# Final normalisation of a two-block transformer kernel: output tiles turned to tokens in rows by TensorE, and two attention steps exchanged

## What was changed

The last multiplication works on tokens in rows. TensorE transposes the 32 blocks of 128x128 of x (already times the gain) into eight PSUM banks: 16 blocks (tiles 0 to 3) right after the last gate product, 4 more (tile 4) before the column sums, and 12 (tiles 5 to 7) after them. The sum of squares is taken as columns (128 tokens by 4) instead of a full 128x512 bank, so Ln and Exp work on 128x4. VectorE and ScalarE then evict four banks each, with the factor as a scalar of each partition; the first bank of VectorE has been copied to SBUF earlier, to free it for the column sums. The gain of tile 7 moves from ScalarE to VectorE. The products of ones beside the sums are gone, GpSimd has no part in the last multiplication, and the output has tokens in rows with 2 KB in each partition per store, as before. In the attention, VectorE, ScalarE and TensorE meet S00.8 ahead of S01.10 in the plan; only VectorE has work in both.

```diff
--- before.py
+++ after.py
@@ -62,7 +62,7 @@
     (206, 0, 1): "N3", (206, 0, 3): "N4", (206, 1, 3): "N5", (206, 1, 5): "N6",
     (208, 2): "P0 S01.1 S00.1", (208, 4): "S01.2", (209, 1): "S01.3", (209, 4): "S00.2",
     (210, 0, 1): "S01.4", (210, 0, 3): "S00.3", (210, 0, 7): "S00.4",
-    (210, 1, 3): "S01.5 S00.5 S01.6 S01.7 S00.6 S01.8", (210, 1, 5): "S01.9 S00.7", (210, 1, 7): "S01.10 S00.8",
+    (210, 1, 3): "S01.5 S00.5 S01.6 S01.7 S00.6 S01.8", (210, 1, 5): "S01.9 S00.7", (210, 1, 7): "S00.8 S01.10",
     (212, 0): "S00.9 D1.s D1.0 S00.10", (212, 1): "D1.1 D1.2", (212, 3): "D1.3", (212, 4): "D1.4 D1.5", (212, 5): "D1.6",
     (213, 3): "D1.7 D1.8", (213, 5): "D1.9", (213, 7): "D1.10",
     (214, 0): "D1.11", (214, 1): "S20.0 S20.1", (214, 2): "D1.12 D1.13", (214, 5): "S20.2",
@@ -350,9 +350,16 @@
         for k in range(8):
             step("pgs", j, k, 304 + j)
         if j == 7:
-            step("sum", 0)
+            for i in range(4):
+                step("tr", i)
         step("pgev", j)
+    for i in range(4):
+        step("trb", 4, i)
+    step("sum", 0)
     step("sum", 1)
+    for i in range(4):
+        for k in range(5, 8):
+            step("trb", k, i)
     step("last")
     return plan
 
@@ -627,6 +634,7 @@
     s_back = [sem(f"s_back{i}") for i in range(2)]
     s_b8 = [sem(f"s_b8{i}") for i in range(2)]
     s_out = [sem(f"s_out{j}") for j in range(8)]
+    tr_p = sig("s_tr_p", tr=lambda i: [i], trb=lambda j, i: [(j, i)] if j == 7 else [])
     s_const = sem("s_const")
 
     xs_hi = sig("s_xs_hi", xs=lambda g, j: [(g, j)])
@@ -735,14 +743,14 @@
     ps_d = sig("s_ps_d", psplit=lambda k: [k])
     pp_p = sig("s_pp_p", pp=lambda j, k, u: [j] if k == 1 and j % 4 != 3 else [])
     pp_a = sig("s_pp_a", ppev=lambda j: [j])
-    pg_d = sig("s_pg_d", pgev=lambda j: [(j, "t"), (j, "m"), (j, "x")])
-    pg_a = sig("s_pg_a", pgev=lambda j: [(j, "sig")] + [(j, "sq"), (j, "x")])
+    pg_d = sig("s_pg_d", pgev=lambda j: [(j, "t")] + [("y", 0)] * (j == 7) + [(j, "m"), (j, "x")] + [(j, "g")] * (j == 7))
+    pg_a = sig("s_pg_a", pgev=lambda j: [(j, "sig"), (j, "sq")] + [(j, "x")] * (j < 7))
     pg_g = sig("s_pg_g", pgev=lambda j: [j] if 1 <= j < 7 else [])
     sum_p = sig("s_sum_p", sum=lambda i: ["sp"] if i else [])
-    end_a = sig("s_end_a", last=lambda: ["ln", "R"])
-    end_d = sig("s_end_d", last=lambda: [("x", j) for j in (0, 1, 3, 4, 6, 7)])
-    end_g = sig("s_end_g", last=lambda: [("x", j) for j in (2, 5)])
-    END_ORDER = (2, 0, 1, 3, 4, 5, 6, 7)
+    end_a = sig("s_end_a", last=lambda: ["ln", "R"] + [("y", i) for i in range(4)])
+    end_d = sig("s_end_d", last=lambda: [("y", i) for i in range(4)])
+    y0 = pp_[:, 0, :]
+    Y_BANKS = ((2, 3, 4, 5), (0, 1, 6, 7))
 
     def down_done(f, j):
 
@@ -825,11 +833,10 @@
                         copy(mv[own, :], mh[own, :]).then_inc(s_st[n, b], 16)
                         copy(mv[other, :], mh[own, :]).then_inc(s_st[n, b], 16)
             elif kind == "last":
-                for n, j in enumerate(END_ORDER):
-                    if n % 2:
-                        e.wait_ge(*(end_g if j in (2, 5) else end_d).at("x", j))
-                        e.dma_start(out[:, j, :], x[:, j, :]).then_inc(s_out[j], 16)
-                for j in END_ORDER:
+                for h, i in ((0, 0), (1, 0), (0, 1), (1, 1), (0, 2), (0, 3)):
+                    e.wait_ge(*(end_a if h else end_d).at("y", i))
+                    e.dma_start(out[:, i, h, :], pp_[:, 4 * h + i, :]).then_inc(s_out[4 * h + i], 16)
+                for j in range(8):
                     e.wait_ge(s_out[j], 16)
 
 
@@ -1170,16 +1177,21 @@
                     table[0] = NLE
                 e.wait_ge(*pg_d.at(j, "x"))
                 act(s, x[:, j, :], ACT.Square).then_inc(pg_a.sem, 1)
-                act(x[:, j, :], x[:, j, :], ACT.Copy, scale=col("gfin2", j)).then_inc(pg_a.sem, 1)
+                if j < 7:
+                    act(x[:, j, :], x[:, j, :], ACT.Copy, scale=col("gfin2", j)).then_inc(pg_a.sem, 1)
             elif kind == "last":
+                r1 = rc[:, 0:4]
                 e.wait_ge(*sum_p.at("sp"))
-                act(R1[:, :], bank(3), ACT.Ln, bias=eps6[:, 0:1], scale=1.0 / 1024).then_inc(end_a.sem, 1)
+                act(r1, bank(2)[:, 0:4], ACT.Ln, bias=eps6[:, 0:1], scale=1.0 / 1024).then_inc(end_a.sem, 1)
                 e.wait_ge(*end_a.at("ln"))
-                act(R1[:, :], R1[:, :], ACT.Exp, scale=-0.5).then_inc(end_a.sem, 1)
-                for n, j in enumerate(END_ORDER):
-                    if n % 2 == 0:
-                        e.wait_ge(*(end_g if j in (2, 5) else end_d).at("x", j))
-                        e.dma_start(out[:, j, :], x[:, j, :]).then_inc(s_out[j], 16)
+                act(r1, r1, ACT.Exp, scale=-0.5).then_inc(end_a.sem, 1)
+                e.wait_ge(*end_a.at("R"))
+                for i in range(4):
+                    e.wait_ge(*tr_p.at(7, i))
+                    act(pp_[:, 4 + i, :], bank(Y_BANKS[1][i]), ACT.Copy, scale=rc[:, i:i + 1]).then_inc(end_a.sem, 1)
+                for i in (2, 3):
+                    e.wait_ge(*end_a.at("y", i))
+                    e.dma_start(out[:, i, 1, :], pp_[:, 4 + i, :]).then_inc(s_out[4 + i], 16)
 
 
 
@@ -1614,16 +1626,28 @@
                     e.wait_ge(*pg_g.at(1))
                 b = j if j >= 6 else pair_banks("pg", j // 2)[j % 2]
                 mul(s, bank(b), R[:, :]).then_inc(pg_d.sem, 1)
+                if j == 7:
+                    e.wait_ge(*tr_p.at(0))
+                    e.tensor_copy(y0, bank(Y_BANKS[0][0])).then_inc(pg_d.sem, 1)
                 e.wait_ge(*pg_a.at(j, "sig"))
                 e.wait_ge(*pp_a.at(j))
                 mul(s, s, pp_[:, j, :]).then_inc(pg_d.sem, 1)
                 e.wait_ge(*pg_d.at(j, "m"))
                 e.tensor_tensor(x[:, j, :], x[:, j, :], s, ALU.add).then_inc(pg_d.sem, 1)
+                if j == 7:
+                    e.wait_ge(*pg_g.at(2))
+                    e.wait_ge(*pg_d.at(7, "x"))
+                    e.tensor_scalar(tml[:, 2, :], x[:, j, :], col("gfin2", j), None, ALU.mult).then_inc(pg_d.sem, 1)
             elif kind == "last":
-                for j in (0, 1, 3, 4, 6, 7):
+                for i in range(4):
                     e.wait_ge(*end_a.at("R"))
-                    e.wait_ge(*pg_a.at(j, "x"))
-                    mul(x[:, j, :], x[:, j, :], R1[:, :]).then_inc(end_d.sem, 1)
+                    src = bank(Y_BANKS[0][i])
+                    if i == 0:
+                        e.wait_ge(*pg_d.at("y", 0))
+                        src = y0
+                    else:
+                        e.wait_ge(*tr_p.at(i))
+                    e.tensor_scalar(pp_[:, i, :], src, rc[:, i:i + 1], None, ALU.mult).then_inc(end_d.sem, 1)
 
 
 
@@ -1787,11 +1811,6 @@
                     e.wait_ge(*pg_g.at(j - 1))
                 e.tensor_tensor(ssq[:, :], tml[:, 0, :] if j == 1 else ssq[:, :], tml[:, j % 6, :],
                                 ALU.add).then_inc(pg_g.sem, 1)
-            elif kind == "last":
-                for j in (2, 5):
-                    e.wait_ge(*end_a.at("R"))
-                    e.wait_ge(*pg_a.at(j, "x"))
-                    e.tensor_tensor(x[:, j, :], x[:, j, :], R1[:, :], ALU.mult).then_inc(end_g.sem, 1)
 
 
 
@@ -2273,13 +2292,38 @@
                     t.then_inc(s_unit, 1)
             elif kind == "sum":
                 i, = a
-                unread(bank(5), 6 if i else 4)
                 if i == 0:
+                    e.wait_ge(*pg_d.at("y", 0))
                     e.wait_ge(*pg_g.at(6))
-                    mm(bank(3), ones[:, :], ssq[:, :], True, False)
                 else:
                     e.wait_ge(*pg_a.at(7, "sq"))
-                    mm(bank(3), ones[:, :], tml[:, 1, :], False, True).then_inc(sum_p.sem, 1)
+                src = tml[:, 1, :] if i else ssq[:, :]
+                for n in range(4):
+                    t = mm(bank(2)[:, n:n + 1], src[:, 128 * n:128 * n + 128], ones[:, 0:1], (i, n) == (0, 0), i == 1, True)
+                if i:
+                    t.then_inc(sum_p.sem, 1)
+            elif kind == "tr":
+                i, = a
+                if i == 0:
+                    e.wait_ge(*pg_a.at(3, "x"))
+                    e.wait_ge(*pg_d.at(3, "t"))
+                for j in range(4):
+                    t = e.transpose(bank(Y_BANKS[0][i])[:, 128 * j:128 * j + 128], x[:, j, 128 * i:128 * i + 128],
+                                    ident[:, :])
+                t.then_inc(tr_p.sem, 1)
+            elif kind == "trb":
+                j, i = a
+                if j == 4 and i >= 2:
+                    e.wait_ge(*pg_d.at(4 + i, "t"))
+                elif j == 4 and i == 0:
+                    e.wait_ge(*pg_d.at(5, "t"))
+                if i == 0:
+                    e.wait_ge(*(pg_a.at(j, "x") if j < 7 else pg_d.at(7, "g")))
+                src = x[:, j, :] if j < 7 else tml[:, 2, :]
```

(8 more changed lines are left out.)

## What the kernel has to compute

```python
def rmsnorm_2(x, g):
    xf = x.astype(jnp.float32)
    y = xf * lax.rsqrt(jnp.mean(xf * xf, axis=-1, keepdims=True) + EPS)
    return (y * g.astype(jnp.float32)).astype(x.dtype)

def stick_breaking_attention(q, k, v):      # 8 heads of 64
    ...
        z = jnp.einsum('bhqd,bhkd->bhqk', q_blk.astype(jnp.float32), kf) * scale
        log_beta = jax.nn.log_sigmoid(z)
        log_not = jnp.where(past, jax.nn.log_sigmoid(-z), 0.0)
        between = lax.cumsum(log_not, axis=3, reverse=True) - log_not
        w = jnp.where(past, jnp.exp(log_beta + between), 0.0)
        return jnp.einsum('bhqk,bhkd->bhqd', w.astype(v.dtype), v)

    # end of second_block; h is (1, 512, 1024), w_ple_gate 1024x1024, w_ple_proj 256x1024
        xn = rmsnorm_2(h, g_ple[i])
        h = h + jax.nn.sigmoid(xn @ w_ple_gate[i]) * (p[i] @ w_ple_proj[i])
    return rmsnorm_2(h, g_final)
```

## The kernel as it stood

| | |
|---|---|
| median of 3 runs | 1903.76 us |
| fastest and slowest run | 1903.61 and 5811.97 us |
| the profiled execution's own time | 1903.95 us |
| its span | 1902.2 us |
| TensorE busy | 1885.4 us (99%) |
| VectorE busy | 1023.4 us (54%) |
| ScalarE busy | 795.7 us (42%) |
| GpSimd busy | 228.8 us (12%) |
| moved by DMA | 192.66 MB, mean 101 GB/s |
| chain that ended last | TensorE 92%, VectorE 4%, ScalarE 2%, issue 1% |

### One profiled run, no edit

How to read it: one execution, slowest core, us unless ns; L and a number is a source line. 1 busy time by engine, 2 the same in 40 slices (tenths; PEclk the granted TensorE clock), 3 DMA queues, 4 the chain that set the end, 5 groups by cost and what they waited for, 6 DMA issues and landing times.

```text
span 1902.2 us, 21278 instructions
## 1 busy us (share of the span) xinstructions
PE 1885.4 (99%) x8693; PEld 1557.3 (82%) x8693; DVE 1023.4 (54%) x1287; ACT 795.7 (42%) x1065; POOL 228.8 (12%) x258
## 2 busy tenths in 40 slices
PE   9999999999999999999999999999999999999997
PEld 7888888878888788888888888888878888888886
DVE  5434443347454666664444344666566777774335
ACT  5323222246444556443232222566564444443234
POOL 2000001201300111130000022111004100001112
PEclk9999999999999999999999999999999999999999
DMA  4422322342241222422323222333213223233231
GB/s 163 164 100 89 101 98 97 98 163 89 78 144 61 95 89 87 142 93 93 106 89 100 100 100 91 121 109 102 89 34 122 89 93 106 89 101 103 96 111 56
DMA packets 54178, 192.66 MB, mean 101 GB/s; under 512 B 7016, under 2 KB 7272, under 8 KB 53184
## 3 DMA queue, kind: packets, MB, share of 16 engines
q1 hardware_dynamic: 48896, 169.89, 27.0%
q0 software_dynamic: 4176, 19.82, 3.0%
q10 hardware_dynamic: 1008, 1.58, 0.2%
HBM read 179.18 MB, written 11.03 MB: 100 GB/s over the span
## 4 chain that ended last, share of the span: by engine, by line
PE 92%; DVE 4%; ACT 2%; issue 1%; DMA 0%; POOL 0%; DVEq 0%; SPq 0%; ACTq 0%; POOLq 0%
PE psum L1801 92%; DVE wl L1195 1%; DVE zv L1192 0%; ACT tml L848 0%; ACT wh L848 0%; DVE tml L1189 0%; DMA x<-in_xT 0%; ACT x L848 0%; ACT at L848 0%; DVE x L1621 0%; DVE x L1189 0%; PE psum L2209 0%; DVE vl L1195 0%; DVE at L1562 0%; DVE mg L1189 0%
## 5 line engine op out<-in xcount | busy, mean ns | idle before, releaser
L1801 PE MATMUL psum<-xh,wh 128*128 128x512 f32 x1760 | 694.2, 394 | 1.4 <-DVE wl L1195 1.0
L1801 PE MATMUL psum<-xh,wl 128*128 128x512 f32 x1760 | 685.3, 389 | 0.0
L1801 PE MATMUL psum<-xl,wh 128*128 128x512 f32 x1760 | 685.1, 389 | 0.0
L1195 DVE TENSOR_TENSOR wl<-wraw,wh 128x1024 fp32r<-128x1024 f32 (+1 forms) x314 | 401.4, 1286 | 393.3 <-ACT wh L848 392.2
L848 ACT ACTIVATE wh<-wraw 128x1024 fp32r<-128x1024 f32 (+1 forms) x314 | 325.5, 1047 | 360.1 <-PE psum L1801 358.7
L1801 PEld LDWEIGHTS psum<-xh,wh 128*128 128x128 f32 x1760 | 330.5, 188 | 78.3 <-issue 8.5
L1801 PEld LDWEIGHTS psum<-xl,wh 128*128 128x128 f32 x1760 | 330.6, 188 | 69.4 <-issue 2.9
L1801 PEld LDWEIGHTS psum<-xh,wl 128*128 128x128 f32 x1760 | 330.4, 188 | 69.5
L1660 POOL TENSOR_TENSOR ssq<-x 128x512 f32<-128x512 f32 x5 | 5.2, 1038 | 714.4 <-DVE x L1274 454.1
L1801 PE MATMUL psum<-wh,xh 128*128 128x512 f32 (+1 forms) x256 | 88.4, 345 | 0.5 <-ACT zv L848 0.4
L1801 PE MATMUL psum<-wh,xl 128*128 128x512 f32 (+1 forms) x256 | 86.0, 336 | 0.0
(11 more groups left out here) (319 smaller groups left out, 2210.8 us busy)
## 6 DMA issues: line engine op xcount, KB each, us to landing
wraw<-in_w_ffn SPq DMA_DIRECT2D x86, 512.0 KB, 3.2
wraw<-in_w_down SPq DMA_DIRECT2D x44, 512.0 KB, 3.2
wraw<-in_w_up SPq DMA_DIRECT2D x44, 512.0 KB, 3.6
wraw<-in_w_qg SPq DMA_DIRECT2D x28, 512.0 KB, 3.6
wraw<-in_w_att SPq DMA_DIRECT2D x24, 512.0 KB, 3.3
wraw<-in_w_dn SPq DMA_DIRECT2D x22, 512.0 KB, 3.4
wraw<-in_w_zu SPq DMA_DIRECT2D x16, 512.0 KB, 3.3
wraw<-in_w_zv SPq DMA_DIRECT2D x8, 512.0 KB, 3.7
```

What stands on the lines that cost most here:

```text
L1195: return e.tensor_tensor(dst, src, hi.bitcast(F32), ALU.subtract)
L1801: return e.matmul(dst, lhsT, rhs, start=start, stop=stop, skip_group_check=skip)
```

## Forecast, written ahead of the run

TensorE was taken to bound nearly the whole kernel, with a chain of square, sum, factor, multiplication and store at the end. Attention 0.6 plus last stage 2.2 made 2.8 us: 1903.8 becomes 1901.0 us, range 1899.5 to 1902.7.

## Timing with the edit

New time over old: 0.9984, so close to no change.

| | before | after |
|---|---|---|
| median | 1904.07 us (20 runs) | 1901.01 us (20 runs, 1900.16 to 1901.56) |
| profiled execution's own time | 1903.95 us | 1901.14 us |
| its span | 1902.2 us | 1899.4 us |

The ratio of the times is 0.9984, 95% interval [0.9977, 0.9990]: 3.06 us less. Two of the 20 executions of the kernel before took 3562 and 5812 us; the ratio leaves them out (without them the median before is 1904.05 us).

A forecast was written before the change was run, and what follows sets the result against it.

The forecast's parts named there:

- The attention: At S00.8 and S01.10: with S00.8 first, TensorE's 0.64 us wait for the low part should go, about -0.6 us.
- The factor: Last stage up to the factor: thin column products, Ln and Exp on 128x4 take 1.75 us, not 2.55: 0.8 less.
- The stores bind: Behind the factor: transfers bind; stores starting 0.8 us earlier with few gaps end near 1899.2, -2.2 us.
- 1.5 us of gaps: Stores before: 6.9 us from about 1894.5 to 1901.4, about 1.5 us of gaps where tiles came late; full rate 5.3.
- ScalarE's evictions: Behind the factor: ScalarE starts at about 1893, ends four evictions of 0.69 us at 1895.8.
- The strongest way to a slower kernel: Last stage: transposes and column sums at half speed delay last sum and ScalarE's start about 3 us; about 1904.7 us.

## Looking back

### Why the prediction was right

The forecast was 1901.0 us (1899.5 to 1902.7), by 0.6 us at the attention and 2.2 us in the last stage; measured were 1901.01 us against 1904.07 us. The main cause of the measured outcome is that the eight stores of the output, which are the last thing on the chain, begin sooner and no longer pause: the factor of the norm is ready 0.92 us sooner behind the last gate product, and the stretch from the factor to the end shrinks from 9.11 to 7.60 us, nearly all of it because GpSimd no longer has a share in the last multiplication. A smaller part, 0.7 to 0.97 us by the medians, is a wait of TensorE in the attention that is gone.

- **The attention, forecast 0.6 us.** Right in mechanism, too small in size. VectorE had stood idle for ScalarE's copy of one head's output while the low part for the next product of another head could already run. With the two steps exchanged the wait of 0.64 us vanished, no new one came up, and the lead lasted to the end. The trace gives 0.84 us: the next product had started 1.02 us behind the one ahead of it, and now starts 0.23 us behind it, since products overlap; the forecast counted the wait alone. It also called the input ready during VectorE's 2.69 us of idleness, but it was there only for the last 1.1 us or so. With everything but the exchange the kernel took 1901.72 us, with it 1901.01 us. With the exchange alone it took 1903.06 us against 1904.03 us, which the interval of the ratio, 0.9986 to 1.0004, does not tell from no difference; there the trace, not the time, carries the verdict.
- **The factor, forecast 0.8 us.** Right in mechanism, measured 0.92 us. The column product was hardly shorter (1.05 us of TensorE for eight thin pieces, 1.12 us for the wide one). The gain is that Ln and Exp on 128x4 took 0.26 and 0.20 us instead of 0.69 and 0.63 us on 128x512. The 20 early transposes took the place of products of ones that nothing read, the copy of one bank took a wait of VectorE, and nothing of them reached the chain: from VectorE's first multiplication of the stage to the product that ends the sum passed 3.52 us before and 3.53 us after.
- **The stores bind, forecast 2.2 us for the last stage.** The last stage shrank by 2.43 us in the trace, and by 2.2 us in the median when it alone was changed. This step carries most of the gain and held under test. With ScalarE's evictions ending more than 1 us later the kernel took 1900.70 us, no more than without that; with half of the stores left out it took 1899.47 us, 1.5 us less; with the factor 1.04 us later it took 1902.01 us, 1.0 us more. Stores of 256 KB take 0.65 us each, eight of them 5.2 us, and two engines that finish eight evictions in 2.5 us stay ahead of them here. The forecast read the old stream from its row as 6.9 us long, where the rates give 6.6 us, and left 0.2 us for gaps in the new one, which had none; the two cancel, so that the stream shrank by 1.4 us as forecast. What it had too small is the earlier start: 0.8 us, where the first byte moved 1.1 us sooner against the start of the stage.
- **Why the stores had paused before.** The forecast said only that tiles came late, and counted 1.5 us of gaps. The reason it left out is GpSimd: its two tiles took 1.7 us each, and beside them two of VectorE's six took 1.75 us instead of 0.69 us. The first gap ended with the store of GpSimd's own first tile, the second with that of VectorE's second slow one. With GpSimd's tiles given to VectorE, and the old layout kept, eight tiles took 4.9 us, the stores ran without a gap, and the last stage fell from 15.18 to 13.80 us (the median of that kernel, 1903.07 us against 1903.93 us, has an interval that includes no change, so this rests on the trace). So 1.38 us of the 1.51 us behind the factor need no transposes at all, only one engine fewer, with its tiles and their stores in plain order; the share of the order was not separated. The new layout brings the 0.92 us ahead of the factor. Behind it, VectorE's first multiplication takes 0.49 us instead of 0.69 us, and 0.13 us are left of that at the end, no more than two traces of the changed stage differ by (12.75 and 12.6 us). The Trainium skill, SBUF — State Buffer, section "Who interferes with whom", says that a VectorE tensor_tensor with both inputs in SBUF contends with GpSimd's reads, and that the port pair they share is an exclusive lock. The trace agrees: the four instructions ended in turn, GpSimd at 1894.90, VectorE at 1895.45, GpSimd at 1896.57 and VectorE at 1897.12, each time VectorE 0.55 us behind GpSimd, about the 0.6 us that one tile costs it in a row of them.
- **ScalarE's evictions, forecast from 1893 to 1895.8 us.** Mis-sized: they ran from 1891.80 to 1894.22. The transposes of the last tiles were issued right behind the column sums and ran beside Ln and Exp, so the first of them were ready with the factor and not 0.7 us after it; the factor itself came 0.5 us before the 1892.3 us of the forecast, mostly by the lead from the attention; and four evictions took 2.42 us and not four times 0.69 us, since they start 0.6 us apart. It cost the sum nothing, because these evictions are off the chain; that is shown by the run in which they ended later.
- **The strongest way to a slower kernel** was that transposes and sums run at half speed. In two of the runs, the one with four stores left out and the one with the factor delayed, the late transposes, though not the sums, did run at the lower clock, and it did no harm: see below.

The agreement to the hundredth is luck, since two misses cancel. The forecast took 2.8 us off 1903.8 us; measured were 3.06 us off 1904.07 us. In the profiled executions 0.87 us (the lead from the attention, up to the last stage) and 2.43 us come to 3.3 us, and a lag of 0.50 us that the kernel after had from its first 60 us on brings them to the 2.8 us by which the spans differ. Against the kernel before, such lags ran from 0.5 us ahead to 0.9 us behind among the kernels traced, as large as the terms that the sum is made of.

### What to carry to other kernels

When the last thing of a kernel is a stream of stores, compare its length with bytes over rate before touching the arithmetic: here 5.2 us of transfers were spread over 6.6 us, and only an earlier first store, no gap between stores, or fewer bytes could move the end. Look at single instructions and not at the mean of a group: "6 tiles, 1037 ns" hid four of 0.69 us and two of 1.75 us. Then look at which tile each store waited for: one gap was a slow tile of VectorE, the other a tile of GpSimd itself. An engine that is added to share a short multiplication can slow the one that it helps; test the kernel without it before a larger rebuild.

### What the runs showed of the hardware

GpSimd held VectorE up in the last multiplication: two VectorE instructions took 1.75 us beside two of GpSimd of 1.7 us, against 0.69 us alone; without GpSimd eight took 4.9 us. That the four ended in turn (see above) suggests that GpSimd was held up as well; the same multiplication on GpSimd alone was not measured.

The clock of TensorE fell in the last stage of some runs, with the same instructions up to there. The stretch 1891.5 to 1893.6 us, busy time by engine, granted clock (PEclk), DMA share and rate; first the changed kernel, then the one with four stores left out (the numbers are length of the stretch, busy us with the number of instructions for TensorE's products, its weight loads, VectorE, ScalarE and GpSimd, then the clock, the share and the rate):

```profile
1891.50:1893.60 2.10, 1.10 (x11) 0.86 (x8) 1.80 (x4) 2.04 (x6) 0.00 (x0) 1.00 0.21 83
```

```profile
1891.50:1893.60 2.10, 2.10 (x11) 1.71 (x9) 1.77 (x4) 2.04 (x5) 0.00 (x0) 0.50 0.00 0
```

In the first the clock stayed at its upper level, 2.4 GHz. In the second it was granted at 0.50, the lower level of 1.2 GHz, while TensorE worked on the late transposes, which then filled 2.10 us of the stretch instead of 1.10 us; TensorE had stood idle for 0.6 us ahead of the last column sums in both. With the factor delayed by two copies on ScalarE, the granted clock was 0.58 in the same stretch. What made the difference between the first two was not tried. ScalarE's evictions still kept pace, 2.52 us for four instead of 2.42 us, and the end hung on the stores in any case.

The stores of the changed kernel ran at 393 to 426 GB/s in full slices. The Trainium skill, DMA: Bandwidth & Descriptors, section "Where 436 GB/s comes from", names 435 GB/s as the ceiling of the fabric and says that transfers between HBM and SBUF are bound by HBM, at about 358 GB/s for a core, half of a stack's rate for each of two cores. This kernel runs on one core. The rate here lies below the first figure and above the second; on the second the measurement decides.
